# Modulation sums on VectorE, transposed router logits and a finer split of the shared expert in a two-layer block

### Which function is being tuned?

```python
c_act = jax.nn.silu(c)                        # c: (1, 1024)
for l in range(DEPTH):                        # DEPTH = 2
    mod = c_act @ ada_w[l] + ada_b[l]         # six vectors of 1024
    sh_m, sc_m, g_m, sh_f, sc_f, g_f = jnp.split(mod, N_ADA, axis=-1)
    h = modulate(rms_norm(x, norm_mix_w[l]), sh_m, sc_m)
    x = x + g_m[:, None, :] * hybrid_mixer(h, w_in[l], ...)
    h = modulate(rms_norm(x, norm_ffn_w[l]), sh_f, sc_f)
    x = x + g_f[:, None, :] * moe_ffn(h, router_w[l], ...)
# in moe_ffn
scores = jax.nn.sigmoid((tokens @ router_w).astype(jnp.float32))
...                                           # groups, top-k, slots, experts
shared = swiglu(tokens, sh_gate, sh_up, sh_down)
```

### What does the change do?

The modulation's weights now come in pieces of 512 KB into four half buffers. VectorE multiplies each piece by its column of `cact` and adds it to a running sum in one of the four (`ada_sums`), 56 pieces in layer 0 and 24 in layer 1, placed between its other work. TensorE then adds up each sum of eight pieces over the partitions with two matmuls against ones (`ada_half`), seven times in layer 0 and three in layer 1. The router's columns become the stationary operand, in two halves of the bank, and a second small matmul against `fold` adds the halves and turns the result back. The shared expert's gate and up are split 3, 1, 1, 3 between the steps of the routing, where they were 4, 2, 2, and the first expert step's pick is made ahead of the shared expert's hidden rows. The loads' semaphore waits follow the new buffers, and the counters of the last norm are shared with others.

```diff
-ADA_SLOTS = {0: (1, 1, 2, 1, 1, 1, 2, 2, 1, 1, 2, 1, 2, 2, 2, 2, 1, 2, 1, 0, 0, 0, 0),
-             1: (0, 0, 0, 1, 1, 1, 1, 1, 1, 1, 0, 1, 1, 0, 1, 0, 1, 0, 1, 0, 0, 0, 0)}
-
-
-def ada_units(l, slot):
-
-    first = ADA_START + sum(sum(ADA_SLOTS[q]) for q in range(l)) + sum(ADA_SLOTS[l][:slot])
-    return range(first, first + ADA_SLOTS[l][slot])
+ADA_LAST = N_W
+ADA_AT = {0: {4: 0, 8: 1, 11: 2, 12: 3, 15: 4, 18: 5, ADA_LAST: 6}, 1: {5: 7, 9: 8, 12: 9}}
+assert [m for at in ADA_AT.values() for m in at.values()] == list(range(len(HALVES)))
+
+
+def ada_summed(m):
+
+    return ADA_START + KD * m + KD
...
+def ada_places():
+
+    places, last = [], [None] * 4
+    free = [0, 1, 2, 3]
+    for v in range(KD * len(HALVES)):
+        m, k = divmod(v, KD)
+        p = free.pop(0)
+        places.append((p, last[p]))
+        last[p] = ("sum", m) if k == 0 else ("part", v)
+        if k:
+            free.append(p)
+        if k == KD - 1:
+            free.append(places[KD * m][0])
+    return places
+
+
+ADA_PLACES = ada_places()
...
+        def ada_part(v):
+            p = ADA_PLACES[v][0]
+            return ada_w[:, p // 2, 1024 * (p % 2):1024 * (p % 2) + 1024]
...
+            def ada_loads(l, ms):
+
+                for m in ms:
+                    n, h = HALVES[m]
+                    if h == 0:
+                        bias_load(n)
+                    for k in range(KD):
+                        v = KD * m + k
+                        if v >= 2:
+                            pool.wait_ge(ada_full[v % 2], 16 * (v // 2))
+                        held = ADA_PLACES[v][1]
+                        if held and held[0] == "sum":
+                            pool.wait_ge(ada_turned, held[1] + 1)
+                        elif held:
+                            pool.wait_ge(ada_used, ADA_START + held[1] + 1)
+                        ada_load(v)
+                        if m == ms[0] and k == 2:
+                            clear_moe(l)
+                    if h == 0 and m != ms[0]:
+                        bias_add(n - 1)
...
+            def ada_sums(l, count):
+
+                end = KD * (max(ADA_AT[l].values()) + 1)
+                for v in range(summed[0], min(summed[0] + count, end)):
+                    m, k = divmod(v, KD)
+                    dve.wait_ge(ada_full[v % 2], 16 * (v // 2 + 1))
+                    total = ada_part(KD * m)
+                    if k == 0:
+                        ins = V.tensor_scalar(total, total, cact[:, k:k + 1], None, ALU.mult)
+                    else:
+                        dve.wait_ge(ada_used, ADA_START + v)
+                        ins = V.scalar_tensor_tensor(total, ada_part(v), cact[:, k:k + 1], total, ALU.mult, ALU.add)
+                    ins.then_inc(ada_used, 1)
+                    summed[0] = v + 1
...
+                if l == 0:
+                    ada_sums(l, 3)
                 for i in range(6):
                     wait_pe_unit(dve, l, U_W + i)
                     conv(i, xbcT, (R_CW, CH_XBC), 2 * i, R_CB, S["conv"])
+                    if l == 0 or i:
+                        ada_sums(l, 2)
...
                 for q in range(9):
                     if q < 8:
                         diff(q)
+                    ada_sums(l, 1)
                     if q:
                         masked(q - 1)
                     if q in (3, 5, 7):
                         y_group((q - 3) // 2)
+                    ada_sums(l, 2)
...
+                dve.wait_ge(S["logits"], 1)
+                V.tensor_copy(logT[:, :], pb[7][:, 0:T]).then_inc(S["logits"], 1)
...
+                make_pick(0, 0)
+                dve.wait_ge(S["wts"], TT)
+                weigh_pick(0, 0, 0)
                 dve.wait_ge(S["silu_g"], TT)
                 for t in range(TT):
                     V.tensor_tensor(h[:, t, :], sg[:, t, :], pb[4 + t][:, DE:2 * DE], ALU.mult).then_inc(S["h_ready"], 1)
-                make_pick(0, 0)
-                dve.wait_ge(S["wts"], TT)
-                weigh_pick(0, 0, 0)
...
-            def ada_unit(u):
-
-                n, k = ADA_UNITS[u]
-                l, i, part = ADA_PASSES[n]
-                if k == 0 and n:
-                    pe.wait_ge(ada_rows, n)
-                if u < ADA_START:
-                    pe.wait_ge(first_in[k // 2], 32)
-                    w = ada_first[:, k, :]
-                else:
-                    buf = (u - ADA_START) % ADA_BUFS
-                    pe.wait_ge(ada_full[buf], 16 * ((u - ADA_START) // ADA_BUFS + 1))
-                    w = ada_w[:, buf, :]
+            def ada_unit(k):
+
+                pe.wait_ge(first_in[k // 2], 32)
                 for g in range(4):
-                    kk = k if part == "A" else k + g // 2
-                    ins = M(pb[2][32 * g:32 * g + 32, :], cact[:, kk:kk + 1].broadcast_to([P, 32]), w[:, 512 * g:512 * g + 512],
-                            start=k == 0, stop=ada_ends(u), skip_group_check=True)
+                    ins = M(pb[2][32 * g:32 * g + 32, :], cact[:, k:k + 1].broadcast_to([P, 32]),
+                            ada_first[:, k, 512 * g:512 * g + 512], start=k == 0, stop=k == KD - 1, skip_group_check=True)
                 ins.then_inc(ada_used, 1)
+
+            def ada_half(m, bank):
+
+                n, h = HALVES[m]
+                pe.wait_ge(ada_rows, n)
+                pe.wait_ge(ada_used, ada_summed(m))
+                for g in range(2):
+                    row = 64 * h + 32 * g
+                    ins = M(bank[row:row + 32, :], ones[:, 0:32], ada_part(KD * m)[:, 512 * g:512 * g + 512], start=True, stop=True,
+                            skip_group_check=True)
+                ins.then_inc(ada_turned, 1)
...
-                for v in ada_units(l, i):
-                    ada_unit(v)
+                if i in ADA_AT[l]:
+                    ada_half(ADA_AT[l][i], pb[2])
...
+                if ADA_LAST in ADA_AT[l]:
+                    ada_half(ADA_AT[l][ADA_LAST], pb[6])
...
+                for k in range(KD):
+                    side = slice(E * (k % 2), E * (k % 2) + E)
+                    ins = M(pb[7][side, 0:T], rw[:, k, :], h2T[:, k, :], start=k < 2, stop=k >= KD - 2)
+                ins.then_inc(S["logits"], 1)
+
+                def rows_turn(i):
+                    t, half = divmod(i, 2)
+                    for k in range(4):
+                        ins = TR(pb[2 * t + half][:, P * k:P * k + P], h2T[:, 4 * half + k, chunk(t)], ident[:, :])
+                    ins.then_inc(S["rows_turned"], 1)
+
+                rows_turn(0)
+                pe.wait_ge(S["logits"], 2)
                 for t in range(TT):
-                    for k in range(KD):
-                        ins = M(pb[7][:, E * t:E * t + E], h2T[:, k, chunk(t)], rw[:, k, :], start=k == 0, stop=k == KD - 1)
+                    ins = M(pb[6][:, E * t:E * t + E], logT[:, chunk(t)], fold[:, :], start=True, stop=True)
                 ins.then_inc(S["logits"], 1)
-
-                for t in range(TT):
-                    for half in range(2):
-                        for k in range(4):
-                            ins = TR(pb[2 * t + half][:, P * k:P * k + P], h2T[:, 4 * half + k, chunk(t)], ident[:, :])
-                        ins.then_inc(S["rows_turned"], 1)
-                shared_gate_up(l, 0)
+                for i in range(1, 4):
+                    rows_turn(i)
+                shared_gate_up(l, 0, range(0, 3))
...
-                shared_gate_up(l, 1, range(0, 2))
+                shared_gate_up(l, 0, range(3, 4))
...
-                shared_gate_up(l, 1, range(2, 4))
+                shared_gate_up(l, 1, range(0, 1))
...
+                shared_gate_up(l, 1, range(1, 4))
+                pe.wait_ge(S["xt_rest"], 4)
+                gather(0, 0, 0)
                 pe.wait_ge(S["h_ready"], TT)
                 for t in range(TT):
                     for hc in range(2):
                         ins = TR(pb[4][:, T * t + P * hc:T * t + P * hc + P], h[:, t, P * hc:P * hc + P], ident[:, :])
                 ins.then_inc(S["h_turned"], 1)
-                pe.wait_ge(S["xt_rest"], 4)
-                gather(0, 0, 0)
...
+        (part % E == np.arange(E)[None, :]).astype(np.float32),
```

More of the change, by code:

```diff
@@ L144, with ada_ends @@
     ADA_PASSES += [(_l, 1, "A"), (_l, 1, "B")] + ([(_l + 1, 0, "A"), (_l + 1, 0, "B")] if _l + 1 < L else [])
-ADA_UNITS = [(n, k) for n, (_, _, part) in enumerate(ADA_PASSES) for k in range(0, KD, 1 if part == "A" else 2)]
+HALVES = [(n, h) for n, (_, _, part) in enumerate(ADA_PASSES) if n for h in range(2 if part == "A" else 1)]
 ADA_BUFS = 2
 ADA_START = KD
-ADA_SLOTS = {0: (1, 1, 2, 1, 1, 1, 2, 2, 1, 1, 2, 1, 2, 2, 2, 2, 1, 2, 1, 0, 0, 0, 0),
-             1: (0, 0, 0, 1, 1, 1, 1, 1, 1, 1, 0, 1, 1, 0, 1, 0, 1, 0, 1, 0, 0, 0, 0)}
-def ada_units(l, slot):
-    first = ADA_START + sum(sum(ADA_SLOTS[q]) for q in range(l)) + sum(ADA_SLOTS[l][:slot])
-    return range(first, first + ADA_SLOTS[l][slot])
+ADA_LAST = N_W
[17 more added lines that the diff above has]
```

(89 more changed lines are left out.)

9 lines of the change are left out of this document (4 added, 5 removed).

### What did one profiled run look like?

One profiled execution on the slowest core, in us unless ns is written; L12 is line 12 of the kernel. 1 busy time (PEld: TensorE's weight loads), 2 busy tenths in 40 slices (PEclk: granted clock), 3 DMA queues, 4 the chain that ended last, 5 costly groups with the idle time before them and its releaser, 6 DMA issues.

```text
span 1730.6 us, 22319 instructions
## 1 busy us (share of the span) xinstructions
PE 1583.6 (92%) x8046; PEld 926.0 (54%) x8047; DVE 528.2 (31%) x1095; ACT 369.6 (21%) x709; POOL 71.5 (4%) x245
## 2 busy tenths in 40 slices
PE   4999999989989998888979999998998999889985
PEld 3777785464444444443457788755444454434442
DVE  1412168343312222111244112864322222121213
ACT  1124235021111111111121233512111111111112
POOL 0111100000020000000000100000002100000000
PEclk9999999989999999999989999998999999999998
DMA  9987731187999999999967553206699999999995
GB/s 362 331 286 245 266 128 49 55 316 284 401 409 409 397 409 409 409 409 409 407 199 267 196 170 116 101 20 238 231 395 409 409 397 409 409 408 409 409 407 234
DMA packets 177490, 528.87 MB, mean 306 GB/s; under 512 B 18784, under 2 KB 64072, under 8 KB 173280
## 3 DMA queue, kind: packets, MB, share of 16 engines
q1 hardware_dynamic: 163872, 481.47, 73.1%
q0 software_dynamic: 8064, 42.00, 6.2%
q10 hardware_dynamic: 5440, 3.90, 0.8%
HBM read 526.27 MB, written 1.05 MB: 305 GB/s over the span
## 4 chain that ended last, share of the span: by engine, by line
PE 74%; DMA 14%; DVE 8%; issue 2%; ACT 1%; SPq 0%; ACTq 0%; DVEq 0%
PE pb L1610 18%; PE pb L1663 13%; PE pb L1579 11%; PE pb L1573 5%; PE pb L1674 5%; PE pb L1621 5%; DMA ring_rest<-in_exp_down 4%; PE pb L1821 4%; DMA ring<-in_exp_down 4%; DMA ring_first<-in_exp_down 4%; PE pb L1511 2%; PE pb L1595 2%; DMA ada_first<-in_ada_w 1%; PE pb L1640 1%; PE pb L1832 1%
## 5 line engine op out<-in xcount | busy, mean ns | idle before, releaser
L1610 PE MATMUL pb<-ring,xe 128*32 128x512 f32 (+2 forms) x1056 | 251.2, 609 | 12.8 <-DMA ada_w<-in_exp_up 7.1
L1579 PE MATMUL pb<-hT,ring 128*128 128x256 f32 x1024 | 233.2, 388 | 3.4 <-ACT hT L608 2.2
L1579 PEld LDWEIGHTS pb<-hT,ring 128*128 128x128 f32 x1024 | 196.8, 194 | 45.9 <-issue 15.0
L1024 DVE SCALAR_TENSOR_TENSOR h<-sg,wslot,pb 128x256 f32<-128x256 f32 x56 | 26.9, 481 | 441.6 <-ACT sg L612 401.1
L1663 PE MATMUL pb<-ring,hidT 128*64 128x512 f32 (+2 forms) x480 | 130.5, 662 | 26.6 <-DMA ring_first<-in_exp_down 15.4
L1073 DVE TENSOR_TENSOR ylo<-pb,yhi 128x512 fp32r<-128x512 f32 x112 | 77.5, 692 | 237.5 <-ACT yhi L635 237.5
L1610 PE MATMUL pb<-ada_w,xe 128*32 128x512 f32 (+2 forms) x432 | 140.6, 610 | 4.1 <-DMA ring_rest<-in_exp_up 4.1
L1610 PEld LDWEIGHTS pb<-ring,xe 128*32 128x32 f32 (+2 forms) x1056 | 76.5, 130 | 119.7 <-issue 119.1
L1621 PE MATMUL pb<-pick,xthi 128*128 128x256 f32 x480 | 134.2, 314 | 1.9 <-issue 1.7
L1610 PE MATMUL pb<-ring_rest,xe 128*64 128x512 f32 (+2 forms) x448 | 130.9, 596 | 1.8 <-DMA ring<-in_exp_up 1.8
L612 ACT ACTIVATE sg<-pb 128x256 f32<-128x256 f32 x60 | 22.9, 385 | 505.3 <-PE pb L1610 492.2
(11 more groups left out here) (343 smaller groups left out, 1765.7 us busy)
## 6 DMA issues: line engine op xcount, KB each, us to landing
ring<-in_exp_gate SPq DMA_DIRECT2D x132, 512.0 KB, 14.0
ring<-in_exp_up SPq DMA_DIRECT2D x132, 512.0 KB, 15.4
ring<-in_exp_down SPq DMA_DIRECT2D x60, 1024.0 KB, 16.3
ring<-in_w_in SPq DMA_DIRECT2D x44, 1024.0 KB, 5.8
ada_w<-in_ada_w POOLq DMA_DIRECT2D x40, 1024.0 KB, 7.3
ring_rest<-in_exp_down SPq DMA_DIRECT2D x40, 1024.0 KB, 16.8
ring_rest<-in_exp_gate SPq DMA_DIRECT2D x56, 512.0 KB, 14.1
ring_rest<-in_exp_up SPq DMA_DIRECT2D x56, 512.0 KB, 15.6
```

The costliest lines, as they stand in the source:

```text
L1024: V.scalar_tensor_tensor(h[:, 0, :], sg[:, 0, :], wslot[:, :], pb[4][:, DE:2 * DE], ALU.mult, ALU.mult).then_inc(S["h_ready"], 1)
L1579: ins = M(bank[:, T * c:T * c + T], w, hT[:, k, :], start=k == 0, stop=k == KD - 1)
L1610: ins = M(pb[4][room * side:room * side + room, :], xe[:, q // 2, kk, at:at + room], w[:, :, k, :], start=kk == 0, stop=kk == KD - 1)
```

### How fast was the old version?

| what | value |
|---|---|
| time, median of 3 (lowest to highest) | 1734.86 us (1731.06 to 1739.5) |
| the profiled execution's own time | 1732.43 us |
| its span in the trace | 1730.6 us |
| mean granted TensorE clock | 0.963 |
| busy: TensorE / VectorE / ScalarE | 1583.6 / 528.2 / 369.6 us |
| chain that ended last | PE 74%, DMA 14%, DVE 8% |
| mixer of layer 0, of layer 1 | about 35 to 350 us, 890 to 1190 us |
| DMA read and written | 526.27 MB and 1.05 MB |

### Did it help?

Faster: a run takes 0.5% less time than it did.

| | before | after |
|---|---|---|
| median (lowest to highest) of 8 runs each, us | 1736.91 (1731.06 to 1740.09) | 1726.07 (1724.58 to 1735.04) |
| ratio | | 0.995, 95% interval 0.9935 to 0.9965 |
| span in the trace, us | 1730.6 | 1722.7 |
| mean granted TensorE clock | 0.963 | 0.952 |
| busy TensorE / VectorE, us | 1583.6 / 528.2 | 1556.8 / 627.5 |

A forecast was written before the change was run, and what follows sets the result against it. The prediction took TensorE to bound the kernel where the change acts, in both mixers' projections and the routing. Its terms, 32 - 6 + 10 = 36 us less, gave 1699 us, with a range of 1683 to 1720 us.

The forecast's parts named there:

- 32 from the mixers: Both layers' mixers: less TensorE time for modulation, plus the 1.7 us load wait and a few like it, gain about 32 us.
- 6 given back: Mixers: waits for late pieces, in order before a convolution or the last norm, cost 6 us; VectorE's other work mostly hides.
- 10 from the routing: Both layers' routing saves 12 us and the expert stream starts earlier by as much; later limited by transfers, so 10 counted.
- That TensorE does 30 us less for the modulation: Mixers' projections: 40 modulation units of 1.00 us, together 40 us, become ten halves of about 1.0 us, 10 us in all.
- two pieces beside a convolution: VectorE in the mixers: a 3.7 us convolution with two pieces makes 6.3 us, under a projection's 7.17 us, so mostly hidden.
- The price of a piece: VectorE's modulation work: a 128x1024 product should take 1.2 to 1.4 us, about 100 us for all 80 pieces.
- The way to the other side: Mixers, strongest rival: late pieces make VectorE delay some 45 groups over 1 us each, ending near 1745 us; slower by over 0.5%: 0.04.
- The routing, 6 us a layer: Routing: faster logits, and a finer split with earlier pick removing a 1.43 us wait, save 6 us a layer, 12 in both.
- where 5 were counted: Routing's logits: from 7.06 us to 1.8 us and a small fold, with eight 256-column matmuls two at a time: 5 us less.
- the prediction set off 2: Expert stages: of the 12 us saved in routing only 10 counted, as the expert stream is later limited by transfers.
- the 9 that it was counted for: Layer 1's mixer: its share of the modulation gain, 12 units of 1.00 us replaced by halves of about 1.0 us each.

### Why was the prediction wrong?

The prediction was 1699 us, 36 less than before, as 32 from the mixers, minus 6 given back, plus 10 from the routing. The kernel took 1726.07 us beside 1736.91 before.

**The main cause: in layer 0 the modulation's weights reach VectorE late, and VectorE, working in order, passes the delay to TensorE.** After the change VectorE idled 28 times between 30 and 240 us, 68.7 us in all, for a piece, and TensorE waited 22 us for VectorE in layer 0's projections, where before it waited 1.7 us for a load. From layer 0's first projection to its logits the kernel took 330.7 us, before it 320.3. With the pieces' loads cut to 64 of 1024 columns, the sums and the pieces in buffers of their own and the clearing of semaphores moved back, the same stretch took 309.6 us; with VectorE's multiply-adds cut to 64 columns as well, 298.0. In this order the late loads hold 21.1 of the 32.7 us between 330.7 and 298.0, and VectorE's own time 11.6. With VectorE's work cut alone the stretch took 329.9, so the loads bind first, and VectorE's time costs next to nothing while they do.

**That TensorE does 30 us less for the modulation: right in size.** Without late pieces and VectorE's work the stretch fell by 22.3 us, from 320.3 to 298.0, where 21 units fewer at 1.0 us each were counted (28 units against 7 halves). A half held TensorE for about 1.0 us, as forecast.

**That only 6 us are given back: wrong, and this is the step that failed.** In layer 0 alone about 33 us were given back, 330.7 against 298.0. The step took two pieces beside a convolution to fit in a projection's 7.17 us (3.7 + 2.6 = 6.3 us), and took waits for late pieces as small. The price of a piece was right, 1.28 us. But the sum left 0.9 us of slack for each projection, so a delay once made is hardly made up, and it asked nothing of the engine that issues the loads. GpSimd issued none for 16 us after the third piece: it waited for the first convolution, then cleared semaphores for some 3 us. The kernel before had a like pause, of 20.5 us, but with 2 MB loaded ahead and TensorE as the reader; the new one has it with 1.5 MB and VectorE in the path of every convolution. With the clearing moved behind the eighth piece the stretch took 323.4 us, and the kernel 1719.25 us beside 1733.82 before in the same series, ratio 0.992 (0.9897 to 0.9943), where the change as it stands has 0.995 (0.9935 to 0.9965). GpSimd's pauses of 8 to 10 us for a finished sum's buffer are not the cause by themselves: with sums and pieces in separate buffers those pauses went, and the stretch took 330.3 us, since the loads then waited for VectorE instead.

**The way to the other side that the prediction named,** pieces late with only two 0.5 MB loads under way, to end near 1745 us, is close to what the modulation part did: alone it took 1741.26 us, ratio 1.003 (1.0013 to 1.0047). So the mechanism stood in the text, as an unlikely case beside a sum that allowed 6 us. Its form differed: not some 45 small delays, but six waits of TensorE for VectorE, of which three (9.04, 5.24 and 5.04 us) make 19.3 of 22.2 us. The landing of the loads in layer 0 shows why pieces came late. Before, a load of 1 MB landed after a median of 7.8 us, after the change one of 512 KB after 5.6 us:

```profile
DMA to landing us min/median/max: 6.1/7.8/11.9
```

```profile
DMA to landing us min/median/max: 3.7/5.6/8.9
```

So half the size took 0.72 of the time. By the issue and landing times in the traces, two of these loads were under way for 63 us and one for 97 us before; after, two for 131 us and one for 49 us. The same 29.4 MB needed a load under way for 160 us before and for 181 us after, though more often two at once. The Trainium skill, DMA: Bandwidth & Descriptors, section on the anatomy of one DMA on GpSimd's path, has each DMA cost a fixed 2.0 us or so plus the bytes at 436 GB/s, by estimate 3.2 us for 512 KB and 4.4 us for 1 MB. The least landings here, 3.7 and 6.1 us, are longer; that halving the size takes off less than half of the time, the trace agrees with.

**A second price the prediction left out: the clock.** Behind its waits TensorE ran at the lower of its two levels. In the changed kernel's trace the four records of a half took 1.92 us right after the wait of 9.04 us, at a granted clock of 0.50, and 1.05 us elsewhere; a projection took 9.53 us right after the wait of 2.44 us, at a mean granted clock of 0.75, and 7.17 us elsewhere. From the first projection to the logits TensorE was idle for 22.5 us more than before, and busy for only 12.1 us less, where some 21 us of work had been removed. So about 9 us of the loss are, by estimate, work done at the lower level. The Trainium skill, TensorE: Matmul & The Clock Gate, section on what is happening, says that the throttled state is the default and that activity releases it, with 1.2 and 2.4 GHz as the levels; the rows agree, with 0.50 right after the wait of 9.04 us and 1.00 from 185 to 210 us, where TensorE had no gap. Windows of 25 us in layer 0, for the kernel before and then for the changed one (columns: stretch, its length, busy us with instructions of TensorE, its weight loads, VectorE, ScalarE and GpSimd, granted clock, DMA share, GB/s):

```profile
60.00:85.00 25.00, 23.26 (x120) 17.02 (x121) 10.83 (x24) 2.38 (x4) 4.09 (x6) 1.00 0.93 322
...
135.00:160.00 25.00, 25.00 (x143) 19.33 (x142) 8.84 (x10) 11.37 (x17) 2.94 (x4) 1.00 0.64 222
160.00:185.00 25.00, 25.00 (x146) 19.47 (x145) 3.74 (x6) 8.21 (x9) 2.12 (x4) 1.00 0.82 302
```

```profile
60.00:85.00 25.00, 20.58 (x84) 16.85 (x85) 21.81 (x39) 2.53 (x5) 4.00 (x8) 0.86 0.77 246
...
135.00:160.00 25.00, 15.96 (x77) 12.08 (x77) 15.19 (x14) 4.30 (x6) 6.46 (x10) 0.88 0.77 253
160.00:185.00 25.00, 24.79 (x122) 21.07 (x119) 14.45 (x17) 11.87 (x13) 6.58 (x10) 0.85 0.76 235
```

VectorE is busy 21.81 of 25 us in the first window, with hardly any slack, and the granted clock fell to 0.86, 0.88 and 0.85 where it had been full.

**The routing, 6 us a layer: right in sum, not in its terms.** From the logits to the first expert step it took 28.4 and 28.6 us against 34.8 and 34.4. With the routing part alone the kernel took 1725.6 us, ratio 0.9942 (0.9919 to 0.9964), as much as the whole change. The logits took 3.49 us and not 1.8, since the price of a matmul was taken from projections at the full clock, and here the granted clock was 0.54; the old logits' 7.06 us were at 0.50 too. That is 3.6 us less, where 5 were counted. In the rest of layer 0's routing the wait of 1.43 us is gone and the turn of the rows takes 2.14 us where it took 3.62; the granted clock from the logits to the first expert step rose from 0.85 to 0.94. What the finer split gave of this no run shows. The expert stages took 3.0 and 2.5 us longer, 5.5 in all where the prediction set off 2. With the modulation part alone, and the old routing, they took 5.4 and 2.8 us longer, so the routing is not shown to be the reason; it stays open.

**Layer 1** took 292.5 us against 304.1 from its first projection to the logits. It took 297.8 us with the routing part alone, its modulation unchanged, and 294.2 us with the modulation part alone. So between 5 and 12 us are the modulation's there, about the 9 that it was counted for. It has 24 pieces where layer 0 has 56.

What stays open: with only the transfers made small the stretch took 320.7 us, 22.7 above the 298.0, and these are shared among the clearing, the buffers and VectorE's time, and no run separates the last two. Small loads also leave more of the DMA engines to the projections' weights: a load of these landed after a median of 6.3 us before, 9.9 us after the change and 5.6 us with small loads, separate buffers and the later clearing together. But no wait of TensorE between 34 and 240 us was for one of them, in any of these traces, so little of the 21.1 us should be theirs. And the wait of 9.04 us before the fourth half's sum, which moving the clearing did not remove (8.44 us were left), was not taken away by itself.

### What carries over to other kernels?

Work that is moved from a busy engine to an idle one puts the idle engine into the path of everything it feeds in order: ask for its slack in each period (here 0.9 of 7.17 us) and for what happens when its new input is late, not for its mean load. When loads are made smaller, don't expect the time of one to fall with its size (here half the size took 0.72 of the time), and ask what the issuing engine waits for between two of them, and how much is loaded ahead of its longest pause. Where a change has two parts, time them apart: here one gave 0.9942 and the other 1.003.

### What did the runs show of the hardware?

A `scalar_tensor_tensor` of 128x1024 fp32 elements in SBUF took 1.284 us at the median on VectorE and a `tensor_scalar` of the same size 0.75 us. In layer 0 a load of 512 KB from GpSimd landed after 5.6 us at the median, mostly with another under way, where one of 1 MB took 7.8 us, mostly alone among its kind. Four records of matmuls took 1.92 us right after a wait of 9.04 us, at a granted clock of 0.50, where the same took 1.05 us behind other matmuls. Clearing the semaphores of the experts' stage held GpSimd for some 3 us.
